# Four tiles of gate codes turned at once and multiplied from four row groups

**Profile.** How to read it: one execution, slowest core, us unless ns; L and a number is a source line. 1 busy time by engine, 2 the same in 40 slices (tenths; PEclk the granted TensorE clock), 3 DMA queues, 4 the chain that set the end, 5 groups by cost and what they waited for, 6 DMA issues and landing times.

```text
span 670.1 us, 7155 instructions; the slowest of 8 cores (661.3 to 670.1 us)
## 1 busy us (share of the span) xinstructions
PE 528.1 (79%) x2446; PEld 346.8 (52%) x2446; DVE 405.1 (60%) x902; ACT 296.3 (44%) x641; POOL 201.8 (30%) x154
## 2 busy tenths in 40 slices
PE   6999999999998938767767867767767866966674
PEld 6998889988898823323323323323323322422254
DVE  4964568644442388648549649548649557634377
ACT  5731735543246543542543542542542543533354
POOL 0000032050016834334434334333333335532200
PEclk8999999999999968997997998998997979999988
DMA  8943043430199989999999999999999999999981
GB/s 228 306 142 122 18 170 103 149 104 1 38 292 304 310 279 313 343 336 341 331 326 345 327 338 339 320 342 342 333 340 335 332 336 338 337 334 329 353 291 63
DMA packets 33494, 178.10 MB, mean 266 GB/s; under 512 B 3873, under 2 KB 10546, under 8 KB 13362
## 3 DMA queue, kind: packets, MB, share of 16 engines
q0 software_dynamic: 18432, 134.23, 59.2%
q1 hardware_dynamic: 14882, 43.29, 20.2%
q10 hardware_dynamic: 144, 0.14, 0.1%
HBM read 176.72 MB, written 0.52 MB: 265 GB/s over the span
## 4 chain that ended last, share of the span: by engine, by line
PE 43%; DMA 35%; DVE 12%; ACT 6%; issue 2%; POOL 1%; SPq 0%; DVEq 0%; POOLq 0%; ACTq 0%
DMA x_rows<-in_experts,x_expert 30%; PE ps L1679 12%; PE ps L958 7%; PE ps L967 5%; DVE x_rows L1570 5%; PE ps L986 3%; PE ps L1158 3%; DMA big_raw<-in_w_chunks 2%; PE ps L1146 2%; PE ps L1253 2%; DMA m_late_raw<-in_w_chunks 1%; DVE big L194 1%; DMA big_raw<-in_xT 1%; PE ps L1124 1%; PE ps L1651 1%
## 5 line engine op out<-in xcount | busy, mean ns | idle before, releaser
L1679 PE MATMUL ps<-x_rows,x_diag 128*128 128x512 f32 x508 | 264.7, 649 | 102.7 <-ACT x_diag L1413 101.2
L1570 DVE CUSTOM_DVE_ANT_0 x_rows<-x_rows,xg 128x1024 f32<-128x1024 f32 x128 | 156.1, 1225 | 140.4 <-DMA x_rows<-in_experts,x_expert 140.0
L1372 POOL DMA_INDIRECT x_rows<-in_experts,x_expert x128 | 151.9, 1187 | 246.3 <-PE ps L1679 234.6
L1679 PEld LDWEIGHTS ps<-x_rows,x_diag 128*128 128x128 f32 x508 | 93.4, 203 | 228.9 <-ACT x_diag L1413 154.7
L1404 ACT ACTIVATE x_acts<-x_dots,s_norm 128x1 f32<-128x1 f32 x128 | 37.7, 294 | 216.0 <-DVE x_dots L1570 215.3
L958 PE MATMUL ps<-w_H,big 128*128 128x256 f32 x320 | 61.1, 286 | 0.0
L1413 ACT ACTIVATE x_diag<-s_ident,x_weight 128x128 f32<-128x128 f32 x127 | 51.0, 401 | 4.2
L1651 PE MATMUL ps<-big,hT 128*128 128x256 f32 x152 | 52.5, 429 | 0.2 <-issue 0.2
L958 PEld LDWEIGHTS ps<-w_H,big 128*128 128x128 f32 x320 | 50.8, 191 | 0.7 <-issue 0.6
L958 PE MATMUL ps<-w_L,big 128*128 128x256 f32 x160 | 45.2, 283 | 0.0
L1407 ACT ACTIVATE x_weight<-x_gate,x_acts 128x1 f32<-128x1 f32 x128 | 37.7, 294 | 4.2
(11 more groups left out here) (299 smaller groups left out, 826.8 us busy)
## 6 DMA issues: line engine op xcount, KB each, us to landing
w_L_raw<-in_w_chunks SPq DMA_DIRECT2D x13, 1024.0 KB, 7.8
big_raw<-in_w_chunks SPq DMA_DIRECT2D x8, 1024.0 KB, 10.7
big_raw<-in_xT SPq DMA_DIRECT2D x7, 512.0 KB, 13.0
big_raw<-in_x_before SPq DMA_DIRECT2D x6, 512.0 KB, 4.4
w_H_raw<-in_w_chunks SPq DMA_DIRECT2D x3, 1024.0 KB, 7.0
m_late_raw<-in_w_chunks SPq DMA_DIRECT2D x2, 1024.0 KB, 10.8
x_rows<-in_experts,x_expert POOLq DMA_INDIRECT x128
m_k_raw<-in_w_chunks SPq DMA_DIRECT2D x1, 1024.0 KB, 10.6
```

What stands on the lines that cost most here:

```text
L1372: nc.gpsimd.indirect_dma_start(rows[i % RING][:], None, a["experts"], bass.IndirectOffsetOnAxis(ap=expert[:, i:i + 1], axis=0))\
L1570: V.tensor_tensor_reduce(out=u, in0=u, in1=xg[:], scale=1.0, scalar=0.0, op0=ALU.mult, op1=ALU.add, accum_out=dots[:, i:i + 1]).then_inc(m ...
L1679: last = mm(ps[:, 4 + half, :], diag[i % DIAG][:], rows[i % RING][:, D + half * BANK:D + (half + 1) * BANK], start=(i == 0), stop=(i == LA ...
```

**Old kernel.**

| what | value |
|---|---|
| median of three runs | 689.74 us (669.08 to 690.7) |
| time of the profiled execution | 671.87 us |
| span of its slowest core | 670.1 us |
| PE busy | 528.1 us (79%) |
| PE weight load busy | 346.8 us (52%) |
| DVE busy | 405.1 us (60%) |
| ACT busy | 296.3 us (44%) |
| chain that ended last, by engine | PE 43%, DMA 35%, DVE 12%, ACT 6% |
| costliest line of that chain | DMA of the expert rows, 30% |

**Computes.**

```python
h = rms_norm(x, g_mix[i])
proj = h @ w_in[i]
qa, ka, va, ra, ga_low, qb, kb, vb = jnp.split(proj, IN_SPLIT_IDX, axis=-1)
log_a = jax.nn.log_sigmoid((ga_low @ w_gla_gate_up[i] + b_gla_gate[i]).astype(jnp.float32)) / GLA_TAU
...
x = x + jnp.concatenate([oa, ob], axis=-1) @ w_out[i]
x = x + peer(rms_norm(x, g_peer[i]), w_peer_q[i], peer_sub_keys[i], peer_u[i], peer_v[i])
```

**Modification.** The code of tile t is written, scaled, to columns 32t to 32t+15 of a wide place, whose other columns stay at the ones that a memset put there. One transpose of 128 of its columns turns four tiles: tile 4g+j lies at rows 32j to 32j+16, with the row of ones. `up` is held four times, at rows 0, 32, 64 and 96, in one array made on the host and loaded by one DMA. The eight products take their 17 rows from four row groups and write four banks (group j to bank 4+j). All eight stand in front of `keys_product(2, 1)`; four of them stood behind it.

```diff
 def z_of(ps, g):
-    return ps[:, 4 + 2 * g:6 + 2 * g, :].rearrange("p b (t c) -> p (b t) c", c=GK)
+    return ps[:, 4:8, g * GK:(g + 1) * GK]
...
-        codeT = a_place[0:RANK + 1, 0:SEQ]
+        code_wide = a_place[:, 0:NT * CODE]
+        codeT = a_place[:, NT * CODE:2 * NT * CODE]
...
-        up = sb("m_up", [RANK + 1, GK])
+        up = sb("m_up", [P, GK])
...
-            sp.dma_start(up[0:RANK, :], a["w_up"]).then_inc(m["const_in"], 16)
-            sp.dma_start(up[RANK:RANK + 1, :], a["b_up"]).then_inc(m["const_in"], 16)
+            sp.dma_start(up[:], a["w_up"]).then_inc(m["const_in"], 16)
...
+            act.wait_ge(m["z_done"], CODES)
             for g in range(2):
-                act.wait_ge(m["z_done"], g + 1)
                 steps(A(la[:, g * 4:g * 4 + 4, :], z_of(ps, g), ACT.Abs))
...
-            code = k_s[:, :, GK:FIRST_W]
-            TT(code, code, rstd_n.unsqueeze(2).to_broadcast([P, NT, RANK]), ALU.mult).then_inc(m["code_ready"], 1)
+            dve.wait_ge(m["ones"], 2)
+            TT(code_wide.rearrange("p (t c) -> p t c", t=NT)[:, :, 0:RANK], k_s[:, :, GK:FIRST_W],
+               rstd_n.unsqueeze(2).to_broadcast([P, NT, RANK]), ALU.mult).then_inc(m["code_ready"], 1)
...
-            V.tensor_copy(codeT[0:RANK, :], ps[0:RANK, 6:8, :].rearrange("p b c -> p (b c)"))\
-                .then_inc(m["code_ready"], 1)
+            V.tensor_copy(codeT, ps[:, 6, 0:NT * CODE]).then_inc(m["code_ready"], 1)
...
-            def gate_logits(g):
-                for t in range(4 * g, 4 * g + 4):
-                    last = mm(ps[:, 4 + t // 2, (t % 2) * GK:(t % 2 + 1) * GK], codeT[:, t * P:(t + 1) * P], up[:],
-                              start=True, stop=True)
-                last.then_inc(m["z_done"], 1)
+            def gate_logits():
+                for g in range(2):
+                    for j in range(CODES):
+                        rows = slice(j * CODE, j * CODE + RANK + 1)
+                        last = mm(z_of(ps, g)[:, j, :], codeT[rows, g * P:(g + 1) * P], up[rows, :], start=True, stop=True)
+                        if g == 1:
+                            last.then_inc(m["z_done"], 1)
...
-            for t in range(NT):
-                last = nc.tensor.transpose(ps[0:RANK, 6 + t // 4, (t % 4) * P:(t % 4 + 1) * P], k_s[:, t, GK:FIRST_W], ident[:])
+            for g in range(2):
+                last = nc.tensor.transpose(ps[:, 6, g * P:(g + 1) * P], code_wide[:, g * P:(g + 1) * P], ident[:])
             last.then_inc(m["codeT_done"], 1)
...
-            gate_logits(0)
+            gate_logits()
             keys_product(2, 1)
-            gate_logits(1)
             keys_product(3, 0)
```

More of the change, by code:

```diff
@@ L53 @@
 RANK = 16
+CODE, CODES = 32, 4
 KEYS, PH, TOPK = 128, 8, 16
@@ L391, in mix_stage @@
         NC_ = D // CW
-        CONSTS = 7 * 16
+        CONSTS = 6 * 16
         W.used.update({C_GK: (m["first_done"], NT), C_GQ: (m["q_done"], 3)})
@@ L757, in vector @@
             dve.wait_ge(m["codeT_done"], 1)
-            dve.wait_ge(m["ones"], 2)
-            V.tensor_copy(codeT[0:RANK, :], ps[0:RANK, 6:8, :].rearrange("p b c -> p (b c)"))\
-                .then_inc(m["code_ready"], 1)
+            V.tensor_copy(codeT, ps[:, 6, 0:NT * CODE]).then_inc(m["code_ready"], 1)
             k_copy(1)
@@ L1864, in by_partition @@
         return np.ascontiguousarray(x.reshape(-1, P, x.shape[1]).transpose(1, 0, 2).reshape(P, -1))
+    up = np.zeros((P, GK), np.float32)
+    for head in range(0, P, CODE):
+        up[head:head + RANK], up[head + RANK] = a["w_gla_gate_up"][0], np.ravel(a["b_gla_gate"])
     first, second = slice(0, CW), slice(CW, 2 * CW)
@@ L1872, in shared_layout @@
         "w_ple": by_partition(a["w_ple_proj"][0]),
-        "w_up": a["w_gla_gate_up"][0],
-        "b_up": a["b_gla_gate"],
+        "w_up": up,
         "g_mixT": np.ascontiguousarray(a["g_mix"][0].reshape(KD, P).T),
```

**Estimate beforehand.** TensorE was taken to bound the changed stage, up to the weight-chunk load. Savings of 2.2 us (gate products) and 0.65 us (transposes) sum to 2.9 us, 0.4%, from 689.7 to 687 us; range 664 to 690 us.

**After the run.** Change in run time: -0.51%.

Nine executions of the changed kernel took 666.73 us in the median (665.06 to 685.24), nine of the kernel before 672.16 us (668.85 to 690.9). Some executions of either kernel take about 3% longer, with cores of one die at a lower clock (0.91 against 0.95 in the changed kernel's 685.24 us), and by their times two of the three known ahead of the prediction, 689.74 and 690.7 us, are of them; the ratio leaves them out. It is 0.9949, 95% interval [0.993, 0.9968]: 3.4 us faster, between 2.2 and 4.7 us (the ratios times 672.16). That is within 2%.

What follows compares the result with a forecast made beforehand.

Steps and rivals of the forecast that it cites:

- The level: Whole kernel: starts from 689.7 us for the kernel before and comes to 687 us after the change.
- What the products cost: Gate products in TensorE's chain: 3.84 us for 16 records falls to 1.6 us, 2.2 us saved.
- four at once throughout: Gate products: if four row groups really run at once, 0.96 us of 3.84 us is left.
- only neighbours overlap: Gate products: only one product's second record overlaps the next one's first; nine slots of 240 ns, 2.2 us, are left.
- The transposes: Code transposes on TensorE: eight taking 0.87 us become two full ones taking 0.22 us, 0.65 us saved.
- That TensorE sets the pace there, and that the gain is kept: Code transposes to key products: TensorE time removed starts the weight-chunk load earlier; a later chunk wait keeps the 2.9 us.
- What lies beside the chain: VectorE's narrower copy and ScalarE's earlier logarithms are off the chain of waits and give nothing.
- The way to the other side: Gate products do not overlap, ScalarE waits for all, larger load: costs about 1 us, 690.7 us; no separate chance given.

**Why the prediction missed the level and had the gain.**

**The main cause.** The kernel became 3.4 us faster because the gate products on 17 rows, taken from four row groups, overlap: their sixteen matmul records take 1.08 us instead of 3.84 us. With all of them sent through one row group again, and everything else left as changed, the kernel was back at the time of the kernel before, ratio 1.0011; there a fall of the clock on five of eight cores took its part. With one row group and the products in two places, where no core's clock fell, the ratio was 1.0006. Of the 3.60 us that the stretch from the transposes to the next chunk load lost, about 2.5 us are the row groups (2.52 us with the products in two places, 2.56 us in one), 0.65 us the transposes, and 0.4 us the single stretch of work. The four banks do not bring the overlap by themselves, as they stayed when it went; whether it needs them is open.

**The level: wrong.** The forecast was 687 us, and 666.73 us was measured. The step that failed is the starting point, "from 689.7", the median of three times (669.08, 689.74 and 690.7 us). Two of these three lay some 3% above the level at which most executions of the kernel agree; nine of them had a median of 672.16 us. The profiled execution, 671.87 us, was the better start, and 671.87 - 2.9 = 669.0 us would have stood 2.2 us beside the result. The range of 664 to 690 us held the time only because it was stretched over all three times.

**What the products cost: right in kind, mis-sized.** I took 1.6 us for what is left of 3.84, between 0.96 (four at once throughout) and 2.2 (only neighbours overlap). It was 1.08, so 2.76 us were saved and not 2.2. The picture in which only neighbouring products overlap is refuted: it needs nine slots of 240 ns, 2.2 us. Of the Trainium skill, the page "TensorE: Matmul & The Clock Gate", section "Part 3: Packing small matmuls — row/col tiling", states 3.07 times the speed, measured for four products on 32 rows each with 512 columns. An estimate by that figure leaves 3.84 / 3.07 = 1.25 us. The trace gives 3.84 / 1.08 = 3.6 times for the whole change, and 3.65 / 1.08 = 3.4 times where only the row groups differ.

**The products in one place: put at nothing.** The forecast had no term for gathering all eight in front of one key product. Split in two again, the stretch grew by 0.44 us with four row groups (12.96 against 12.52) and by 0.40 us with one (15.48 against 15.08). 0.20 us of the 2.76 us and the 0.19 us by which the key products became shorter belong here.

**The transposes: right at their place.** 0.65 us was forecast and 0.65 us came (0.87 to 0.22). That it reaches the end by itself was not shown.

**That TensorE sets the pace there, and that the gain is kept: right.** From the transposes to the chunk load the stretch became 3.60 us shorter, and the difference was there at the end of the attention stage. With the products sent through one row group and made three times over, TensorE's stretch was longer by 17.6 us and the kernel slower by 17.7 us.

**What lies beside the chain: right.** VectorE's copy fell from 1.20 to 0.41 us and ScalarE's exponentials began at 71.09 instead of 75.15 us, but ScalarE then waits for the chunk in both kernels (2.53 us before, 2.02 us after). Putting four of the products back behind the next key product, which starts those steps later, left the ratio at 0.9954.

**The way to the other side: did not come.** It needed products that do not overlap, and 690.7 us, 1 us more than before. The overlap was there. The run that took it away in the single stretch shows a price that this rival did not name: the clock fell on five of eight cores, and key products of 11.43 us took 12.91 us. Even so the kernel came out level with the one before.

The sum was 2.9 us, or 0.4%, and 0.51% was measured (0.32 to 0.70%). The step down was forecast on the right mechanism and somewhat short, with 1.6 us a pick between two bounds; the level it started from was wrong.

**What to carry to other kernels.**

Small products with few rows are worth spreading over the row groups when TensorE sets the pace: count how many records fit into the group's time, as one record gets no shorter. Before counting a gain, find what the TensorE work frees; here it was a buffer whose load carried the chain, and every microsecond counted. When two pieces of such work stand apart, price their joining too; it was 0.4 us here. Start a forecast from the level at which executions agree with the profile, not from the median of three times that lie 3% apart.

**What the runs showed of the hardware that was not expected.**

The granted clock can fall while PE is counted as 100% busy. With sixteen records on 17 rows, one after another for 3.65 us, it fell from 1.00 (2.4 GHz) to 0.50 (1.2 GHz) on five of eight cores; with 48 of them it fell on all eight after 4 to 5 us and stayed at 0.50 until they ended. Full products followed in both runs, at 0.50 at first, and the clock came back to 1.00 during them. The same sixteen in two pieces of 1.92 us with 3.06 us of full products between them left it at 1.00, and so did the sixteen overlapped ones in 1.08 us. Whether overlapping would also keep the clock up where such products are many, no run here shows. The page "TensorE: Matmul & The Clock Gate" of the Trainium skill, section "Part 1: The HAM clock gate (the "warmup" mystery)", says that the clock gate is set by how busy the engine has been lately and names two states, half and full rate. The two levels agree with these rows. The busy share that the profile shows is not what sets them: it was 100% at 1.00 and at 0.50.

A group of such products costs something beside its records: the overlapped sixteen split into two groups of eight took 1.28 us instead of 1.08, and the stretch grew by 0.44 us; with one row group it grew by 0.40 us. The Trainium skill, "TensorEngine Tiling (Array Packing)", section "Key Properties", says that a change of tiling mode drains the engine; the cost has that sign, but no run here takes it apart.
